# Projecting the values of a decoder step with tokens on partitions instead of turning them

**Profile.** How to read it: one execution, slowest core, us unless ns; L and a number is a source line. 1 busy time by engine, 2 the same in 40 slices (tenths; PEclk the granted TensorE clock), 3 DMA queues, 4 the chain that set the end, 5 groups by cost and what they waited for, 6 DMA issues and landing times.

```text
span 627.9 us, 11219 instructions; the slowest of 8 cores (621.6 to 627.9 us)
## 1 busy us (share of the span) xinstructions
PE 592.0 (94%) x4433; PEld 560.2 (89%) x4433; DVE 414.5 (66%) x637; ACT 312.6 (50%) x548; POOL 187.6 (30%) x192
## 2 busy tenths in 40 slices
PE   4899989999999999699779999999999999999996
PEld 4789988999999997466569999999999999999996
DVE  3743799755211212686668888888876499999772
ACT  3744110011211211557637777778664578777761
POOL 0100042000031000500000788886122088888000
PEclk9897999999999999899879999999999799999999
DMA  7833874702133203400437888899755398999801
GB/s 229 306 105 114 281 228 160 278 0 70 34 101 102 68 1 135 169 1 1 169 135 243 250 269 262 254 302 338 261 195 144 68 293 294 283 277 332 300 1 35
DMA packets 30339, 111.28 MB, mean 177 GB/s; under 512 B 4648, under 2 KB 6952, under 8 KB 29520
## 3 DMA queue, kind: packets, MB, share of 16 engines
q1 hardware_dynamic: 26288, 96.26, 47.9%
q0 software_dynamic: 2240, 13.82, 6.8%
q10 hardware_dynamic: 1760, 0.49, 0.4%
HBM read 104.57 MB, written 5.99 MB: 176 GB/s over the span
## 4 chain that ended last, share of the span: by engine, by line
PE 84%; DVE 6%; issue 3%; ACT 3%; DMA 2%; POOL 1%; SPq 1%; DVEq 0%; ACTq 0%; POOLq 0%
PE ps L1442 33%; PE ps L1507 25%; PE ps L1441 12%; PE ps L1474 3%; DVE sm L1182 2%; DMA xraw<-x_all 2%; PE ps L1444 1%; PE ps L1718 1%; PE ps L1611 1%; PE ps L1760 1%; PE ps L1524 1%; ACT sm L768 1%; DVE hroot L1246 1%; ACT chi L832 1%; PE ps L1584 1%
## 5 line engine op out<-in xcount | busy, mean ns | idle before, releaser
L1257 DVE TENSOR_TENSOR clo<-craw,chi 128x1024 fp32r<-128x1024 f32 (+1 forms) x130 | 175.8, 1360 | 9.8 <-ACT chi L832 9.8
L1442 PE MATMUL ps<-xm_b,chi 128*128 128x304 f32 (+1 forms) x704 | 173.1, 337 | 0.4 <-DVE clo L1257 0.4
L832 ACT ACTIVATE chi<-craw 128x1024 fp32r<-128x1024 f32 (+1 forms) x130 | 146.6, 1130 | 26.0 <-PE ps L1442 25.9
L1441 PE MATMUL ps<-xm_b,clo 128*128 128x152 f32 (+1 forms) x616 | 146.2, 237 | 0.0
L1507 PE MATMUL ps<-xs,whi 128*128 128x344 f32 x672 | 126.7, 321 | 1.8 <-issue 1.8
L1442 PEld LDWEIGHTS ps<-xm_b,chi 128*128 128x128 f32 x704 | 127.2, 190 | 0.7 <-DVE clo L1257 0.6
L1441 PEld LDWEIGHTS ps<-xm_b,clo 128*128 128x128 f32 x616 | 118.5, 192 | 0.0
L1507 PEld LDWEIGHTS ps<-xs,whi 128*128 128x128 f32 x672 | 109.2, 188 | 4.0 <-issue 3.9
L1442 PE MATMUL ps<-hm,chi 128*128 128x304 f32 (+1 forms) x352 | 86.2, 338 | 0.0
L616 POOL TENSOR_TENSOR gate<-gate,frstd 128x152 f32<-128x152 f32 (+1 forms) x44 | 64.1, 1456 | 58.7 <-DVE gate L1332 42.7
L1441 PE MATMUL ps<-hm,clo 128*128 128x152 f32 (+1 forms) x336 | 77.9, 232 | 0.0
(11 more groups left out here) (240 smaller groups left out, 846.2 us busy)
## 6 DMA issues: line engine op xcount, KB each, us to landing
craw<-w_gu SPq DMA_DIRECT2D x88, 512.0 KB, 5.0
craw<-w_down SPq DMA_DIRECT2D x32, 704.0 KB, 7.9
wraw<-w_in SPq DMA_DIRECT2D x22, 512.0 KB, 6.7
xraw<-x_all SPq DMA_DIRECT2D x8, 516.0 KB, 14.3
craw<-w_out SPq DMA_DIRECT2D x8, 512.0 KB, 6.5
cache<-win_k POOLq DMA_DIRECT2D x1, 2048.0 KB, 11.8
o_win_k<-cache POOLq DMA_DIRECT2D x1, 2048.0 KB, 10.5
cache<-win_v POOLq DMA_DIRECT2D x1, 2048.0 KB, 9.9
```

The lines of the kernel that those rows point to most:

```text
L832: act.activation(chi[c % HI][:, 0:n], craw[c % RAW][:, 0:n], ACT.Copy).then_inc(chunk_hi, 1)
L1257: tt(clo[c % RAW][:, 0:n], craw[c % RAW][:, 0:n], chi[c % HI][:, 0:n].bitcast(F32), ALU.subtract).then_inc(chunk_lo, 1)
L1441: mm(bank[:, n:2 * n], w[1][:, tile], xk[:, 0], start=False, stop=False)
L1442: r = mm(bank[:, 0:2 * n].rearrange("p (s n) -> p s n", s=2), w[0][:, tile], xk, start=start, stop=stop)
```

**Old kernel.**

| what | before |
|---|---|
| time, median of 3 runs (range) | 632.61 us (629.79 to 633.62) |
| profiled execution: its time / span of the slowest core | 629.73 / 627.9 us |
| TensorE busy (share of the span) | 592.0 us (94%) |
| TensorE weight loads busy | 560.2 us (89%) |
| VectorE / ScalarE / GpSimd busy | 414.5 / 312.6 / 187.6 us |
| chain that ended last, TensorE's share | 84% |
| granted TensorE clock, mean of the slowest core | 0.97 |

**Reference program.**

```python
def rms_norm(x, g, eps=RMS_EPS):
    xf = x.astype(jnp.float32)
    y = xf * lax.rsqrt(jnp.mean(xf * xf, axis=-1, keepdims=True) + eps)
    return (y * g.astype(jnp.float32)).astype(x.dtype)

def ab_project(xn, pos, w_in):               # xn: 1024 prompt rows, or 8 x 8 sample rows; w_in: 1024 x 3072
    h = jnp.einsum('bsd,de->bse', xn, w_in)
    qa, ka, va, qb, kb, vb = jnp.split(h, SPLITS, axis=-1)
...
            xn_p, xn_s = rms_norm(hp, ln_mix[layer]), rms_norm(hs, ln_mix[layer])
            qa, ka, va, qb, kb, vb = ab_project(xn_p, pos_p, w_in[j])
            o_a = dilated_attn_prompt(qa, ka, va)
            o_b = diff_attn_prompt(qb, kb, vb, lam)
            hp = hp + ab_merge(o_a, o_b, subln_g[j], lam_init, w_out[j])
...                                          # the same for the sample, over its caches and its new keys and values
        hp = hp + swiglu(rms_norm(hp, ln_ffn[layer]), w_gate[layer], w_up[layer], w_down[layer])
```

**Patch.** A value step now has a block of 128 tokens as the stationary operand and two weight tiles side by side (256 output channels) as the moving one: 4 pairs of tiles x 8 blocks of tokens, 24 matmuls of 256 columns each, whose result has tokens on partitions. ScalarE evicts it with the token's factor as its scale. The sample's values come from the raw weights (unsplit fp32) in four column groups, whose sums a small matmul with a picking matrix brings together. The slots of the weight tiles and the order of their loads change, and the sample's work moves to other places between the steps. Constants and buffers are placed anew; the first eight weight tiles of the output projection get their high parts in another region.

```diff
         def w_slot(u):
-            return u if u < 8 else u % 4 if u < 16 else u % 2
+            return u if u < 8 else 2 + u % 2 if 12 <= u < 16 else u % 4
         def whi_slot(u):
-            return u % 5 if u < 10 else u % 3
+            return u % 5 if u < 10 else u % 4
+        def unit_used(u):
+            return (unit_done, u + 1) if u < PROJECTED else (v_done, VSTEPS * ((u - PROJECTED) // 2 + 1))
...
+        AFTER_V = {(0, 3): ["samples1", "new_scores"], (0, 7): ["probs", "vnew0"], (1, 1): ["past_valuesA"], (1, 3): ["samples2"],
+                   (1, 4): ["vnew1"], (2, 0): ["past_valuesB"], (2, 3): ["samples3"], (2, 4): ["vnew2"], (3, 2): ["vnew3"],
+                   (3, 4): ["new_values"]}
+        V_BANK = [3, 4, 5, 0, 1, 2] * 4 + [3, 4, 0, 1, 2, 3, 4, 5]
...
-            for u in range(2, len(UNITS)):
+            for u in (*range(2, 14), 16, 17, 14, 15, *range(18, len(UNITS))):
                 w_load(u)
...
-                if u == 14:
+                if u == 12:
                     sp.dma_start(x[:], d["x_all"].rearrange("k p n -> p k n")[:, :, C0:NT]).then_inc(own_loaded, 16)
...
-            sp.wait_ge(last_unit_begun, 1)
+            sp.wait_ge(*aux_full("past_valuesB"))
             sp.dma_start(pmask[:], d["masks"]).then_inc(masks_loaded, 16)
...
+            def v_out(p, n):
+                r = VSTEPS * p + n
+                act.wait_ge(v_done, r + 1)
+                src = ps[:, V_BANK[r], 0:2 * P]
+                if r == 0:
+                    act.wait_ge(k_ready, KD)
+                act.activation(v[:, n, 2 * P * p:2 * P * (p + 1)], src, ACT.Copy, scale=rcol[:, n:n + 1]).then_inc(out_v, 1)
...
-            def turn_values(m):
-                pe.wait_ge(out_kv, KD + m + 1)
-                for i, part in enumerate("ab"):
-                    b = aux(f"vt{m}{part}")
-                    for k in range(4):
-                        r = pe.transpose(b[:, k * P:(k + 1) * P], vt[:, m % 2, (4 * i + k) * P:(4 * i + k + 1) * P], ident[:])
-                    r.then_inc(aux_done, 1)
+            def v_step(p, n):
+                r = VSTEPS * p + n
+                if n == 0:
+                    pe.wait_ge(w_lo, PROJECTED + 2 * p)
+                b = bank_before(r)
+                if b < 0:
+                    pe.wait_ge(out_kv, 7 if r < 3 else 8)
+                else:
+                    pe.wait_ge(out_v, b + 1)
+                w = (whi_two[p % 2], wlo_two[p % 2])
+                bank = ps[:, V_BANK[r], 0:2 * P].rearrange("p (a n) -> p a n", a=2)
+                for k in range(KD):
+                    for i, (a, b) in enumerate(PASSES):
+                        mv = mm(bank, xs[:, k, b, n * P:(n + 1) * P], w[a][:, :, k * P:(k + 1) * P],
+                                start=(k == 0 and i == 0), stop=(k == KD - 1 and i == 2))
+                mv.then_inc(v_done, 1)
...
+                elif job.startswith("samples"):
+                    p = int(job[7])
...
+                    for half in range(2):
+                        for g in range(4):
+                            k = 4 * half + g
+                            r = mm(b[32 * g:32 * g + T, 0:2 * P].rearrange("p (a n) -> p a n", a=2), xsam[:, k],
+                                   wraw_two[p % 2][:, :, k * P:(k + 1) * P], start=(half == 0), stop=(half == 1))
+                    r.then_inc(aux_done, 1)
...
-                    pe.wait_ge(*unit_out(len(UNITS) - 2))
-                    pe.wait_ge(*unit_out(len(UNITS) - 1))
+                    pe.wait_ge(out_v, NV - 2)
...
             scores(0)
-            turn_values(KD - 1)
-
-            for i in range(2):
-                b = aux(f"vnew{i}")
-                for j in range(4):
-                    m = 4 * i + j
-                    r = pe.transpose(b[0:T, j * P:(j + 1) * P], vsam[:, m], ident[:])
-                r.then_inc(aux_done, 1)
...
```

More of the change, by code:

```diff
@@ L52 @@
 CONST_W = 132
+PROJECTED = 16
 UNITS = [("k", 0), ("k", 1)] + [("q", m) for m in range(KD)] + [("k", m) for m in range(2, KD)] + [("v", m) for m in range(KD)]
@@ L166, in build_step @@
         qsam = placed("qsam", XM + 1024, [P, KD, 4 * T])
[L167 to L174, removed]
+        pages = placed("pages", XM + 2048, [P, NPAGE], I32)
+        page_rows = placed("page_rows", XM + 2080, [P, NPAGE], I32)
+        pick = placed("pick", XM + 2112, [P, 4 * 3 * T])
+        rcol = placed("rcol", XM + 2496, [P, KD + 1])
+        quarters = placed("quarters", XM + 2560, [P, 1])
+        pick_new = placed("pick_new", XM + 2592, [P, T])
+        sample_sq = placed("sample_sq", XM + 2624, [P, KD, T])
+        xsam = placed("xsam", XM + 2624, [P, KD, T])
+        sam_sums = placed("sam_sums", XM + 2880, [P, 2, P])
+        vparts = [placed(f"vparts{i}", (XM + 3904, RSTD)[i], [P, 2 * P]) for i in range(2)]
+        sp_ = placed("sample_probs", XM + 4928, [P, PAST + T])
+        vnew = placed("vnew", XM + 4928, [T, D])
         XR = region(KD * 2 * NT * 4)
@@ L195, in build_step @@
         lamtmp = placed("lamtmp", VR + 30656, [P, 2, HEAD])
-        vt = placed("vt", TR, [P, 2, NT])
         cache = placed("cache", RING, [P, NPAGE, 4, P])
@@ L199, in build_step, with halves @@
         w_at = (W0, W0 + 4096, TR, TR + 4128, RING, RING + 4096, RING + 8192, RING + 12288)
[L200 to L208, removed]
+        wraw_two = [placed("wraw_two0", W0, [P, 2, GU_W]), placed("wraw_two1", TR, [P, 2, NT])]
+        wlo_two = [placed("wlo_two0", W0, [P, 2, GU_W], F32R), placed("wlo_two1", TR, [P, 2, NT], F32R)]
+        whi_two = [placed(f"whi_two{i}", W0 + 8192 * (i + 1), [P, 2, GU_W], F32R) for i in range(2)]
+        def halves(two):
+            return [t[:, i, 0:GU_W] for t in two for i in range(2)]
+        wraw = halves(wraw_two) + [placed(f"wraw{i}", w_at[i], [P, GU_W]) for i in range(4, 8)]
+        wlo = halves(wlo_two) + [placed(f"wlo{i}", w_at[i], [P, GU_W], F32R) for i in range(4, 8)]
+        whi = halves(whi_two) + [placed("whi4", W0 + 8192 + 4096 * 4, [P, GU_W], F32R)]
+        st_ = placed("scores_turned", RING + 40992, [P, NPAGE + 1, P])
+        pmask = placed("pmask", RING, [P, 4, S])
         sm = placed("sm", XR + 16384, [P, 4, S])
@@ L251, in build_step, with chi_of @@
         chi = [placed(f"chi{i}", RING + SLOT * i, [P, DOWN_W], F32R) for i in range(HI)]
+        chi_out = [placed(f"chi_out{i}", XR + 4 * GU_W * i, [P, GU_W], F32R) for i in range(HI)]
+        def chi_of(c):
+            return chi_out[c % HI] if c < KD else chi[c % HI]
         ps = st.enter_context(nc.psum_tensor("ps", [P, 8, 512], F32))
@@ L268, in build_step @@
         x_hi, x_lo, squared_dve, squared_act = sem("x_hi"), sem("x_lo"), sem("squared_dve"), sem("squared_act")
-        first_squares, sample_squared, k_raw = sem("first_squares"), sem("sample_squared"), sem("k_raw")
+        first_squares, sample_squared, xsam_ready, k_raw = sem("first_squares"), sem("sample_squared"), sem("xsam_ready"), sem("k_raw")
         rcol_ready, pick_ready = sem("rcol_ready"), sem("pick_ready")
         w_hi_half, w_lo_half = sem("w_hi_half"), sem("w_lo_half")
-        w_hi, w_lo, unit_done, last_unit_begun = sem("w_hi"), sem("w_lo"), sem("unit_done"), sem("last_unit_begun")
+        w_hi, w_lo, unit_done, v_done, out_v = sem("w_hi"), sem("w_lo"), sem("unit_done"), sem("v_done"), sem("out_v")
         out_q, out_kv = sem("unit_out_q"), sem("unit_out_kv")
@@ L339, in build_step @@
                ("past_scoresA0", 6, "dve"), ("past_scoresA1", 7, "dve"), ("past_scoresB0", 6, "dve"), ("past_scoresB1", 7, "dve"),
[L340 to L345, removed]
+               ("samples0", 6, "act"), ("samples1", 7, "act"),
+               ("new_scores", 6, "dve"), ("probs0", 7, "act"), ("probs1", 6, "act"), ("probs2", 7, "act"), ("vnew0", 6, "act"),
+               ("past_valuesA", 7, "act"), ("samples2", 6, "act"), ("vnew1", 7, "act"), ("past_valuesB", 6, "act"),
+               ("samples3", 7, "act"), ("vnew2", 6, "act"), ("vnew3", 7, "act"),
                ("new_values", 6, "dve"), ("sample_turned", 7, "dve")]
@@ L374, in aux_free, with bank_before @@
             return aux_read(earlier[-1]) if earlier else None
-        AFTER = {3: ["squares"], 5: ["spread"], 10: ["past_scoresA"], 12: ["past_scoresB"], 16: ["new_scores"], 17: ["vt0", "probs"],
-                 18: ["vt1", "past_valuesA"], 19: ["vt2"], 20: ["vt3"], 21: ["vt4", "past_valuesB"], 22: ["vt5"], 23: ["vt6"]}
+        AFTER = {3: ["squares"], 5: ["spread"], 10: ["past_scoresA"], 12: ["past_scoresB"], 13: ["samples0"]}
+        VSTEPS = KD
+        AFTER_V = {(0, 3): ["samples1", "new_scores"], (0, 7): ["probs", "vnew0"], (1, 1): ["past_valuesA"], (1, 3): ["samples2"],
+                   (1, 4): ["vnew1"], (2, 0): ["past_valuesB"], (2, 3): ["samples3"], (2, 4): ["vnew2"], (3, 2): ["vnew3"],
+                   (3, 4): ["new_values"]}
+        V_BANK = [3, 4, 5, 0, 1, 2] * 4 + [3, 4, 0, 1, 2, 3, 4, 5]
+        NV = 4 * VSTEPS
+        def bank_before(r):
```

(125 more changed lines are left out.)

**Estimate beforehand.** TensorE's matmuls were taken to set the pace where the change acts. Terms -2.0 - 3.8 + 7 + 1 + 1 gave +3.2 us; predicted 636 us, range 626 to 644.

**After the run.** Run time went up by 2.2%.

The changed kernel is slower by 2.2%: ratio 1.0221 to the kernel before, 95% interval 1.0119 to 1.0322; that is about 14 us of 631.3. The forecast was 636 us.

What follows compares the result with a forecast made beforehand.

Steps and rivals of the forecast that it cites:

- The first pause: Before unit 11: unit 12's weights wait for unit 10, their copies precede the keys' scaling; unit 11 moves back 7 us.
- The rest of the key units: Loads of units 13 to 15 with one unit of lead add 1 us; lower granted clock after the idle stretch, 1 us.
- The value stretch: Key units to last value unit: matmuls +2.3 us, sample's work +2.8, seven turnings of 0.87 and 1 of waits saved; 2.0 shorter.
- The price of a step: Value steps: 768 matmuls of 256 columns at 121 ns each, 93.1 us against 90.8, so 2.3 us more.
- the sample's products: Value stretch: 32 of 256 columns at half of 1.85 us per 16 of 512; with small matmuls some 2.8 us more.
- The end of the projection: After the last value unit: no full-width eviction, turning or copying of the sample's values before scores and exponentials; 3.8 us less.
- The rival on the other side: Load lands in 3.1 us, later loads and clock cost nothing, steps cost by columns alone: 628 us or less; no separate chance.

**Why the prediction was wrong.**

The forecast was 636 us, 3 us slower, with a range up to 644; the kernel came out about 14 us slower. The direction and the main place were right. Two terms of the sum were not, and gaps in TensorE's issue were no term of it at all.

**Main cause: the weights of key units 12 to 15 are loaded into two slots instead of four.** Each load then waits for the unit two ahead rather than four ahead. In the program order of ScalarE and VectorE the copies of those weights stand ahead of the keys' scaling, rotation and eviction, for which TensorE waits, and in the trace these begin only behind the copies (core 0: the copies at 78.59 and 79.68, the scaling at 80.82). This rule alone, put into the kernel before, made it 1.0192 times as long (1.0157 to 1.0227), some 12 us. With the four slots and the old order of the loads put back, the changed kernel took 1.0020 times as long as before (0.9990 to 1.0051) in place of 1.0221.

**The first pause: size about right.** The forecast moved unit 11 back by 7 us. The pause ahead of it grew from 3.3 to 9.9 us, mean over the cores: 6.6 us.

**The rest of the key units: mis-sized, and this was a large error.** "The loads of units 13 to 15 have only one unit of lead, for which I add 1 us, and 1 us for a lower granted clock after the idle stretch." From the end of unit 10 to the end of unit 15 the changed kernel takes 75.4 us instead of 62.4, 13.0 more; 6.6 are the pause and about 1 is a product of the sample moved there, so these two terms were some 5 us, not 2. With the two slots alone, put into the kernel before, they were 6.0. On core 0 units 11 and 12 took 24.81 us instead of 22.98, as four microseconds after the pause went at a granted clock of 0.50, that is 1.2 GHz. The Trainium skill says the same in "TensorE: Matmul & The Clock Gate", section "What's actually happening": the idle array falls to half its clock and activity gives it back. Then, on that core, the load of unit 15's weights began at 121.45 and landed 6.44 us later; behind it came two copies, a rotation and an eviction, and TensorE stood still for 2.6 us before unit 15. The forecast had allowed for the load, but not for what stands behind it on VectorE.

**The value stretch, forecast 2.0 us shorter: wrong, for two reasons.** It came out 2.9 us longer in the mean, and 3.9 with the one of the sample's four products that had moved in among the key units. The price of a step was right: 24 matmuls of 256 columns took 2.84 to 2.90 us (96 in 11.35 to 11.58), 118 to 121 ns each, with 121 forecast. For an isolated matmul the Trainium skill gives N / 2.4 + 2.5 ns on the same page, section "Back-to-back issue gap", an estimated 109 ns for 256 columns, and says that in a stream of weight loads and matmuls both set the spacing. The steps here are such a stream, some 10 ns above that estimate, and the measurement decides.

The first reason is that the sample's products were priced at half. The forecast read 16 records in the trace as 16 matmuls of 512 columns, and the program issues 8 there, each fp32 matmul with two records. Four sets of eight products took 0.98 us each, 3.9 us in place of the 1.85 in the sum, and the four small matmuls behind them 0.53 to 0.59 us each, 2.2 us in place of about 1. So even without gaps the stretch, with three of the four sets in it, takes 104.3 us, against 104.0 before.

The second reason was not foreseen. While the indirect gathers of the cached values ran, TensorE had issue gaps on cores 4 to 7, and the stretch took 105.7 to 110.7 us there, most on cores 5 and 7, whose granted clock fell to 0.50 behind the gaps. With the four slots back and direct loads of as many bytes in place of the gathers, the value steps had no such gaps on any of the eight cores, and the kernel was 0.9936 times as long as before (0.9892 to 0.9980), against 1.0020 with the gathers.

**The end of the projection, forecast 3.8 us shorter: right.** From the last value step to GpSimd's first scaling it took 5.8 us instead of 9.5, as no eviction of full width, turning or copy stands between.

**Which step failed:** the 2 us for the later loads and the clock, which measured about 5, and the -2.0 us for the value stretch, which measured +2.9 (mean over the cores, and up to +6.7 on one), or +3.9 with the moved product. The rival on the other side, that the loads land in 3 us, cost nothing more, and steps cost by columns alone, fell too: on core 0 the loads did land in 3.4 to 6.4 us, and the pause was long all the same, as three instructions follow the load in series (the two copies and the scaling, 4.6 us); and a matmul of a step took 118 to 121 ns, where 256 columns at 2.4 GHz are 107.

Left open: by what way the gathers hold up TensorE's issue, and why in the value steps on cores 4 to 7 alone; neither was tried. The direct loads also brought their bytes at another pace (on core 5 at up to 419 GB/s, against 346 with the gathers), so it is not told apart whether the indirect addressing or the pace and time of the transfers matters. In the kernel before, where the gathers ran beside matmuls of 344 columns, the stretch took 104.0 us on every core. But long matmuls are no safeguard: with the four slots back, TensorE waited for issue in unit 12 beside the gathers of the cached keys, 0.7 and 1.5 us on cores 4 and 5, and 2.7 us on core 5 in the run with direct loads of the values.

**What to carry to other kernels.**

When a buffer rule takes lead from a load, price the whole row behind it: the load, its copies, and everything that stands after those copies on in-order engines, then the clock that the pause costs. Trading fewer long matmuls for more short ones was about neutral here (768 of 256 columns at 118 to 121 ns against 576 of 344 at 158); the 3.7 us that it gave at the end of the stage were lost to a slot rule that the new steps could do without, as the run with the four slots put back shows. Count the instructions that the program issues before a group of records in the trace is used as a price.

**What the runs showed of the hardware.**

- TensorE can stand for want of issue inside a run of matmuls that wait for nothing the profile shows: 3.6 us in three waits on one core, in steps of 256 columns beside eight indirect gathers from GpSimd, and none beside eight direct loads of as many bytes (2 MB). Beside other such gathers the same core waited 2.7 us between matmuls of 344 columns.
- A gap of that kind costs more than itself: the same core's value stretch grew by 6.6 us (110.9 against 104.3), as its granted clock fell to 0.50 in the stretch behind the gaps.
- An fp32 matmul has two records in the trace where one of the split fp32 kind has one: eight products of 256 columns in four column groups show as 16 and take 0.98 us.
